# A recurrent block whose high weight halves are written by casting transfers of GpSimd

**Trace summary.** The page is one execution under the profiler, slowest core; times in us unless marked ns, Lnnn a source line. Parts: engine busy times, 40 slices in busy tenths (PEclk is TensorE's granted clock), DMA queues, the critical chain, the costliest instruction groups (busy, mean ns, idle before and its releaser), DMA issues.

```text
span 1546.4 us, 25487 instructions
## 1 busy us (share of the span) xinstructions
PE 1512.0 (98%) x9222; PEld 1485.0 (96%) x9222; DVE 1126.0 (73%) x1750; ACT 664.5 (43%) x961; POOL 140.1 (9%) x212
## 2 busy tenths in 40 slices
PE   9999999999979999999999999999999999999998
PEld 8999999989979999999999999998779999999998
DVE  4798888879987877689887777986997575344442
ACT  4533342369965333332343333225655553333321
POOL 0001000000120000001000000100742000000000
PEclk9999999999989999999999999999999999999999
DMA  9576676623433656667556556763222134344421
GB/s 376 208 250 211 230 244 222 197 69 104 155 100 105 216 182 194 201 222 235 176 177 190 190 184 224 244 192 114 79 82 89 49 109 150 123 135 137 151 93 41
DMA packets 68281, 257.08 MB, mean 166 GB/s; under 512 B 7584, under 2 KB 8608, under 8 KB 67968
## 3 DMA queue, kind: packets, MB, share of 16 engines
q1 hardware_dynamic: 48944, 187.57, 36.5%
q0 software_dynamic: 18512, 67.58, 13.4%
q10 hardware_dynamic: 768, 1.19, 0.2%
HBM read 253.68 MB, written 2.63 MB: 166 GB/s over the span
## 4 chain that ended last, share of the span: by engine, by line
PE 88%; DVE 6%; ACT 3%; issue 2%; POOL 0%; DVEq 0%; ACTq 0%; POOLq 0%
PE bank L573 26%; PE bank L575 25%; PE bank L574 25%; DVE tmp_a L1583 2%; DVE h_lo L1602 1%; ACT w_hi_sb L1022 1%; PE wide L875 1%; DVE w_lo_sb L1495 1%; PE bank L586 1%; PE bank L652 1%; PE bank L897 0%; DVE wide L1514 0%; PE bank L707 0%; PE wide L684 0%; ACT rgs L1274 0%
## 5 line engine op out<-in xcount | busy, mean ns | idle before, releaser
L1022 ACT ACTIVATE w_hi_sb<-raw 128x1024 fp32r<-128x1024 f32 (+3 forms) x308 | 344.2, 1122 | 475.8 <-PE bank L575 451.6
L573 PE MATMUL bank<-h_hi,w_hi_sb 128*128 128x384 f32 x1567 | 530.0, 338 | 3.5 <-DVE tmp_a L1707 1.3
L1495 DVE TENSOR_TENSOR w_lo_sb<-raw,w_hi_sb 128x1024 fp32r<-128x1024 f32 (+3 forms) x308 | 402.4, 1307 | 171.9 <-ACT w_hi_sb L1022 169.2
L575 PE MATMUL bank<-h_hi,w_lo_sb 128*128 128x384 f32 x1567 | 527.3, 337 | 0.0
L574 PE MATMUL bank<-h_lo,w_hi_sb 128*128 128x384 f32 x1567 | 527.2, 336 | 0.0
L573 PEld LDWEIGHTS bank<-h_hi,w_hi_sb 128*128 128x128 f32 x1567 | 295.3, 188 | 7.8 <-DVE w_lo_sb L1495 2.9
L574 PEld LDWEIGHTS bank<-h_lo,w_hi_sb 128*128 128x128 f32 x1567 | 295.4, 188 | 0.0
L575 PEld LDWEIGHTS bank<-h_hi,w_lo_sb 128*128 128x128 f32 x1567 | 295.1, 188 | 0.0
L573 PE MATMUL bank<-a_hi,w_hi_sb 128*128 128x384 f32 x704 | 236.9, 336 | 1.5 <-DVE a_lo L1718 1.5
L574 PE MATMUL bank<-a_lo,w_hi_sb 128*128 128x384 f32 x704 | 236.6, 336 | 0.0
L575 PE MATMUL bank<-a_hi,w_lo_sb 128*128 128x384 f32 x704 | 236.6, 336 | 0.0
(11 more groups left out here) (322 smaller groups left out, 1583.7 us busy)
## 6 DMA issues: line engine op xcount, KB each, us to landing
raw<-in_ffn_in SPq DMA_DIRECT2D x176, 512.0 KB, 3.8
ada_raw<-in_ada_w POOLq DMA_DIRECT2D x128, 512.0 KB, 3.6
raw<-in_ffn_out SPq DMA_DIRECT2D x64, 704.0 KB, 4.3
raw<-in_rg_in SPq DMA_DIRECT2D x20, 512.0 KB, 3.6
ada_first<-in_ada_w SPq DMA_DIRECT2D x8, 1024.0 KB, 17.5
raw<-in_rg_out SPq DMA_DIRECT2D x8, 640.0 KB, 3.8
raw<-in_gla_qk SPq DMA_DIRECT2D x8, 512.0 KB, 3.8
raw<-in_gla_v SPq DMA_DIRECT2D x8, 512.0 KB, 3.3
```

What stands on the lines that cost most here:

```text
L573: pe.matmul(out, w_hi_sb[:, slot, w], hi[k], start=start and j == 0, stop=False)
L575: last = pe.matmul(out, w_lo_sb[:, slot, w], hi[k], start=False, stop=stop and j == len(ks) - 1)
L1022: A(w_hi_sb[:, s, 0:w], raw[:, s, 0:w], ACT.Copy).then_inc(w_hi, 1)
L1495: V.tensor_tensor(w_lo_sb[:, s, 0:w], raw[:, s, 0:w], w_hi_sb[:, s, 0:w].bitcast(F32), ALU.subtract).then_inc(w_split, 1)
```

**Old kernel.**

| | before |
|---|---|
| median of 3 runs | 1546.97 us (1546.51 to 1548.39) |
| the profiled execution | 1548.09 us, span 1546.4 us |
| TensorE busy | 1512.0 us (98%) |
| VectorE busy | 1126.0 us (73%) |
| ScalarE busy | 664.5 us (43%) |
| GpSimd busy | 140.1 us (9%) |
| roundings on ScalarE, line 1022 | 308, 344.2 us |
| low halves on VectorE, line 1495 | 308, 402.4 us |

**Reference program.**

```python
def rglru_mixer(h, w_in, conv_w, conv_b, w_a, b_a, w_i, b_i, lam, w_out, h0_f, h0_b):
    gate_br, x_br = jnp.split(h @ w_in, 2, axis=-1)
    xc = centred_dwconv(x_br, conv_w, conv_b)
    y_f, s_f = rglru_scan(xc, w_a[0], b_a[0], w_i[0], b_i[0], lam[0], h0_f, False)
    y_b, s_b = rglru_scan(xc, w_a[1], b_a[1], w_i[1], b_i[1], lam[1], h0_b, True)
    y = (y_f + y_b).astype(h.dtype) * jax.nn.gelu(gate_br)
    return y @ w_out, jnp.stack([s_f, s_b], axis=1)
```

**Patch.** For 20 of the 28 weight blocks of the recurrent block (from the ninth on) and for the eight output blocks, GpSimd issues a transfer from the float32 weights in device memory straight into the float32r high half. ScalarE leaves these 28 blocks out. The raw blocks are still loaded by SyncE, and VectorE waits for the raw block and the transfer instead of ScalarE's count. GpSimd's ten `low_y` calls now stand between the transfers: the first three after blocks 17, 22 and 24, the others before the fifth output block.

```diff
+CAST_FROM = 2 * RING
+CAST = range(BASE["rg"] + CAST_FROM, BASE["rg_out"] + DC)
+LOW_Y_AFTER = [17, 22, 24]
...
+        w_cast = [sem(f"w_cast{s}") for s in range(RING)]
...
+            def cast_block(n):
+
+                s, at = n % RING, BASE["rg"] + n
+                pool.wait_ge(w_used, at - RING + 1)
+                w = w_hi_sb[:, s, 0:WIDTH[at]]
+                if n >= len(RG_SEQ):
+                    src = d["rg_out"][n - len(RG_SEQ)]
+                elif RG_SEQ[n][0] == "g":
+                    m = RG_SEQ[n][1]
+                    g = len(gates_of(m))
+                    w = w.rearrange("p (a k) -> p a k", a=g)
+                    src = d["rg_gates"][m:m + g].rearrange("a p k -> p a k")
+                else:
+                    src = d["rg_in"][2 * RG_SEQ[n][1] + (RG_SEQ[n][0] == "b")]
+                pool.dma_start(w, src).then_inc(w_cast[s], 16)
...
                 if f == 0:
-                    for m in range(RC):
-                        low_y(m)
+                    for n in range(CAST_FROM, len(RG_SEQ) + DC):
+                        if n == len(RG_SEQ) + RING:
+                            for m in range(3, RC):
+                                low_y(m)
+                        cast_block(n)
+                        if n in LOW_Y_AFTER:
+                            low_y(LOW_Y_AFTER.index(n))
...
+                if n in CAST:
+                    return
+                if n == CAST[-1] + 1:
+                    act.sem_inc(w_hi, len(CAST))
                 act.wait_ge(w_loaded[s], off * 16 + 16 * (n // RING + 1))
...
-                dve.wait_ge(w_hi, off * 2 * RING + (n + 1))
+                if n in CAST:
+                    dve.wait_ge(w_loaded[s], 16 * (n // RING + 1))
+                    dve.wait_ge(w_cast[s], 16 * ((n - CAST[0]) // RING + 1))
+                else:
+                    dve.wait_ge(w_hi, off * 2 * RING + (n + 1))
```

**Outcome.** The kernel needs nearly the same time, 0.37% more.

The changed kernel takes 1554.03 us (median of 7 runs, 1551.54 to 1556.57); the kernel before, run beside it, takes 1548.23 (1545.93 to 1551.2). The ratio is 1.0037, 95% interval 1.0027 to 1.0047: slower by 5.8 us (0.37%). The profiled execution took 1553.22 us, with a span of 1551.5. ScalarE's busy time falls from 664.5 to 639.5 us, VectorE's stays (1125.2), TensorE's falls by 2 us.

What follows compares the result with a forecast made beforehand. In the recurrent block no engine was seen to have much room, and VectorE, in order, could win only idle time. The sum was 1547 + 1 to 2 + 2.5 = about 1550.5 us, range 1544.5 to 1554.5.

Steps and rivals of the forecast that it cites:

- VectorE was forecast 4 us ahead when it reached weight block 25: Recurrent block before 440 us: late ScalarE results idle VectorE about 8 us, of which 4 were expected back.
- block 25 was forecast to cost some 6 us: At weight block 25: transfer lands at 416, where VectorE began at 412.90; the 4 us won gone, about 2 lost.
- VectorE's work stays and only its waits for ScalarE can be won: Recurrent block: VectorE runs in order and can win only idle time from late ScalarE results, about 8 us before 440.
- a rounding followed the freeing of its slot at once: All 28 blocks: rounding began when its slot came free; a transfer needs 0.53 us of issue and about 3.8 to land.
- most slots come free early enough: Across the 28 transfers: early slots cover the added latency, except at blocks 25 and 26 and at output block 4.
- two places: Latency not covered at blocks 25 and 26, about 2 us lost, and at output block 4, 2.5 to 3 us later.
- GpSimd's third low half holds up the transfers of weight blocks 25 and 26: GpSimd issues both only after that low half, which waits for ScalarE's high half, near 409; the transfer lands at 416.
- went into the sum with 1 to 2: Term for the delay at blocks 25 and 26: 1 to 2 us added to 1547, though about 2 were called lost.
- output block 4 comes 2.5 to 3 us later: Slot freed near 459.2; transfer lands near 463.5, low half ends near 465 instead of 462.0; 2.5 in the sum.
- The landing time: For every transfer: 0.53 us of issue and about 3.8 us to land; 3.6 used at blocks 25 and 26.

**Why the kernel became slower, and the prediction point by point.**

The main cause: VectorE, which runs in order and was busy for 58.9 of the 60 us between 380 and 440 us before, stopped where a transfer landed later than ScalarE's rounding had ended. Where ScalarE had stood ready, as at weight block 21 (counted from 0) and at output block 4 (the fifth), the high half used to be there 1.1 to 1.4 us after TensorE had freed its slot; by transfer it was there 5.3 and 4.2 us after. Weight block 25's transfer was issued only 9 us after its slot came free, because GpSimd first waited for ScalarE at its third low half of the mixer's output. In the changed kernel VectorE waited 11.2 us for transfers and 3.9 us less for ScalarE; the recurrent block grew by 6.5 us and the kernel by 5.8. With that low half moved behind three more transfers and the last four output blocks given back to ScalarE, only 2.0 us of the loss were left. With 28 plain transfers of nearly the same size issued by GpSimd but awaited by nobody, the time was that of before (ratio 1.0002, 0.9993 to 1.0011).

The prediction was 1550.5 us, slower, with a range up to 1554.5. The median is 1554.03, close to the upper end; against the kernel before in the same runs the loss is 5.8 us where 3.5 were forecast. That it came so near is in part luck, since two errors offset each other: VectorE was forecast 4 us ahead when it reached weight block 25 and was 1.4 us late at block 24, and block 25 was forecast to cost some 6 us (those 4 and about 2 more) and cost 3.6.

- That VectorE's work stays and only its waits for ScalarE can be won: held. Up to the fourth output block these waits fell by about 3.0 us (8.7 to 5.7), where 4 were forecast. With transfers for weight blocks 8 to 21 alone ScalarE was freed and the kernel was still 2.0 us slower.
- That a rounding followed the freeing of its slot at once: only in part. It did at weight block 21 (the rounding began 0.1 us after) and at output block 4. At block 14 ScalarE was behind, and the rounding ended 7.6 us after the slot was free, so that a transfer came no later. Over the 28 blocks the high half was ready 0.7 to 9.0 us after its slot before.
- That most slots come free early enough, so that all is covered but two places: this step failed. Ahead of weight block 22 VectorE waited four times, 3.85 us in all, in profiled executions of the edited kernels 3.4 to 5.2 us. That took back what ScalarE had given: the low half of block 22, forecast to be some 4 us ahead, started 1.3 us late. Two executions with the same program up to there lay 1.6 us apart, but all five with these transfers were 1.4 to 3.2 us late at block 21, and none ahead.
- That GpSimd's third low half holds up the transfers of weight blocks 25 and 26: held, and VectorE stood idle for 2.79 us there. The clock times agree with the forecast (high half near 409, measured 409.50; landing at 416, measured 416.5) because the recurrent block began 1.3 us earlier in this execution. Counted from the norm ahead of the block, the high half came 2.5 us sooner than before, where 4.3 were forecast, and block 25 came 5.0 us late. Block 24 had come 1.4 late, so this place cost 3.6: the idle time, and an instruction of VectorE on one column that took 0.97 us in place of 0.21 beside GpSimd's low half. The forecast's own landing of 416 lies 3.1 us behind 412.90, but it went into the sum with 1 to 2. Part of the lateness was made up, and 4.2 us stood at the fourth output block.
- That output block 4 comes 2.5 to 3 us later: held nearly. The lateness grew from 4.2 to 6.5 us there, and TensorE stood idle for 2.83 us. With transfers for weight blocks 22 to 27 and the output blocks alone the kernel lost 8.5 us.
- The landing time was taken from rows of the quieter kernel, 3.6 and 3.8 us. Measured were 4.5 and 5.6 (medians), with DMA engines busy for 0.73 to 0.85 of the time between 360 and 440 us, where it had been 0.32 to 0.47; added transfers that nobody awaited landed after the same 4.5. Three of the four transfers that VectorE awaited ahead of block 22 landed 5.0 us after their issue. By an estimate from these numbers (1.4 us more at each of the three than the 3.6 of before) at most 3.4 of the missed 3.85 us is this longer landing; no run shows it apart. At the two places that the forecast did count the landing was near its figures, 4.1 us at block 25 and 3.9 at output block 4.

ScalarE's relief did not shorten TensorE's pause late in the block but moved it. From 400 to 420 us TensorE was busy for 19.39 us before and 15.98 after (granted clock 1.00 and 0.94), since it waited 3.1 us for weight block 25's low half; from 420 to 440 us for 9.55 and 12.36 (0.82 and 0.93), where its wait for ScalarE's gates had fallen from 4.7 to 3.0 us. Ahead of the output blocks it then waited 6.8 us for VectorE's low half of the fourth, as it had before (5.7).

The Trainium skill, "DMA: Bandwidth & Descriptors", section "Issuing engines are not separate DMA queues", says that transfers issued from different engines share the same DMA engines and interleave. The trace agrees: with GpSimd's transfers beside them, SyncE's raw loads landed after 4.4 and 5.2 us in place of 3.6 and 3.8.

**What to carry to other kernels.**

Moving a step from an engine to a transfer trades busy time for latency: before doing so, list for each buffer when it comes free and when the next engine in order needs it, and take the landing time at the DMA load that the change itself makes. Here nothing was lost where the old step itself had come late (weight block 14); where it had been prompt (block 21), the transfer's latency showed. An engine that works in order and is full can turn a late arrival into lost time, and here the relief of another engine, ScalarE, did not show in the end time, since VectorE set the pace. A queue that also holds compute with waits of its own (here GpSimd's low halves, at which it once stood for 9.7 us) delays every transfer behind it.

**What the runs showed of the hardware.**

A casting transfer was no dearer than a plain one: 512 KB into the float32r half landed after 4.5 us (median of 13), and 512 KB as plain float32 at nearly the same points of the program also after 4.5.

GpSimd's low half of one 128 x 384 block took 1.01 us in the changed kernel at 398 us, where VectorE ran instructions with one input in PSUM, and 2.31 us at 410 us, where VectorE ran ones with both inputs in SBUF; a VectorE instruction on a single column took 0.97 us there in place of 0.21. Either side can pay: in the kernel before, at 381 us, GpSimd's low half took 1.01 us and a scan of VectorE beside it 1.72 in place of 0.99. The Trainium skill, "SBUF — State Buffer", section "Who interferes with whom", says that a VectorE instruction with two inputs in SBUF contends with a GpSimd instruction that reads SBUF; the trace agrees.

The waits for transfers ahead of weight block 22 differed between single executions of five kernels, 3.4 to 5.2 us, with the same program up to there.
